# A trunk of mLSTM, GLA and SwiGLU on 8 cores: the first loads in four groups of two chunks instead of 1, 1, 2, 2, 2

**Trace summary.** The page is one execution under the profiler, slowest core; times in us unless marked ns, Lnnn a source line. Parts: engine busy times, 40 slices in busy tenths (PEclk is TensorE's granted clock), DMA queues, the critical chain, the costliest instruction groups (busy, mean ns, idle before and its releaser), DMA issues.

```text
span 809.8 us, 9618 instructions; the slowest of 8 cores (806.7 to 809.8 us)
## 1 busy us (share of the span) xinstructions
PE 795.3 (98%) x3826; PEld 665.9 (82%) x3826; DVE 476.3 (59%) x658; ACT 380.4 (47%) x519; POOL 111.6 (14%) x123
## 2 busy tenths in 40 slices
PE   8999999999999999999999999999999999999996
PEld 6888878888788888888888888888787899888885
DVE  5585368889554333333442333334669987899984
ACT  4433257876333222232112222233348776897664
POOL 0001054344220111110000011111110220000000
PEclk9999999999999999999999999999999999999999
DMA  7813220103932222322222232212324427999991
GB/s 179 275 60 150 70 87 1 53 1 85 347 136 87 97 86 99 104 78 104 104 104 104 104 103 71 91 49 104 105 100 151 139 84 249 303 339 340 337 334 42
DMA packets 18477, 110.49 MB, mean 136 GB/s; under 512 B 2176, under 2 KB 2944, under 8 KB 6400
## 3 DMA queue, kind: packets, MB, share of 16 engines
q1 hardware_dynamic: 18288, 109.85, 40.5%
q10 hardware_dynamic: 144, 0.03, 0.0%
HBM read 109.34 MB, written 0.52 MB: 136 GB/s over the span
## 4 chain that ended last, share of the span: by engine, by line
PE 87%; DVE 4%; DMA 4%; ACT 3%; issue 2%; SPq 1%; ACTq 0%; DVEq 0%
PE bank L367 86%; DMA raw<-in_w 4%; ACT w_hi L807 2%; DVE w_lo L1263 1%; SPq L336 1%; ACT decay L935 0%; PE bank L559 0%; PE bank L519 0%; DVE o_gate L1434 0%; DVE hs L1422 0%; DVE den L1414 0%; PE bank L762 0%; DVE hs L1451 0%; PE bank L705 0%; DVE hs L1425 0%
## 5 line engine op out<-in xcount | busy, mean ns | idle before, releaser
L1263 DVE TENSOR_TENSOR w_lo<-raw,w_hi 128x2048 fp32r<-128x2048 f32 (+1 forms) x87 | 195.9, 2265 | 136.4 <-ACT w_hi L807 136.2
L807 ACT CAST w_hi<-raw 128x2048 fp32r<-128x2048 f32 (+1 forms) x97 | 180.3, 1875 | 82.9 <-PE bank L367 77.0
L367 PE MATMUL bank<-hB_hi,w_hi 128*128 128x512 f32 x392 | 153.7, 392 | 0.4 <-DVE w_lo L1263 0.4
L367 PE MATMUL bank<-hB_lo,w_hi 128*128 128x512 f32 x392 | 152.5, 389 | 0.0
L367 PE MATMUL bank<-hB_hi,w_lo 128*128 128x512 f32 x384 | 149.4, 389 | 0.0
L1024 ACT ACTIVATE silu<-silu 128x512 f32<-128x512 f32 x22 | 13.9, 632 | 166.0 <-DVE silu L1512 166.0
L367 PEld LDWEIGHTS bank<-hB_hi,w_hi 128*128 128x128 f32 x392 | 73.6, 188 | 15.8 <-DVE w_lo L1263 0.5
L367 PEld LDWEIGHTS bank<-hB_lo,w_hi 128*128 128x128 f32 x392 | 73.6, 188 | 15.4 <-issue 0.2
L367 PEld LDWEIGHTS bank<-hB_hi,w_lo 128*128 128x128 f32 x384 | 72.1, 188 | 14.9
L367 PE MATMUL bank<-hA_hi,w_hi 128*128 128x512 f32 x200 | 79.1, 396 | 3.0 <-DVE w_lo L1304 1.3
L367 PE MATMUL bank<-hA_hi,w_lo 128*128 128x512 f32 x200 | 77.9, 390 | 0.0
(11 more groups left out here) (241 smaller groups left out, 1332.0 us busy)
## 6 DMA issues: line engine op xcount, KB each, us to landing
raw<-in_w SPq DMA_DIRECT2D x94, 1024.0 KB, 6.7
xT<-in_x SPq DMA_DIRECT2D x7, 512.0 KB, 9.9
raw<-in_w SPq DMA_DIRECT2D x9, 256.0 KB, 9.8
raw<-in_w_gate SPq DMA_DIRECT2D x2, 512.0 KB, 6.8
raw<-in_w SPq DMA_DIRECT2D x2, 512.0 KB, 4.1
raw<-in_w SPq DMA_DIRECT2D x6, 128.0 KB, 5.5
xT<-in_x SPq DMA_DIRECT2D x2, 256.0 KB, 5.2
w_a<-in_a SPq DMA_DIRECT2D x1, 512.0 KB, 4.4
```

Of the source, the lines that this page charges most:

```text
L367: return nc.tensor.matmul(out, lhsT, rhs, start=start, stop=stop)
L807: S.copy(w_hi[at][:, 0:w], raw[i][:, 0:w]).then_inc(w_hi_ready, 1)
L1263: V.tensor_tensor(w_lo[at][:, 0:w], raw[i][:, 0:w], w_hi[at][:, 0:w].bitcast(F32), ALU.subtract).then_inc(w_lo_ready, 1)
```

**Timings so far.**

| | before |
|---|---|
| time, median of 3 runs | 811.36 us (810.68 to 829.45) |
| time of the profiled execution | 811.56 us |
| its span, slowest core (all cores) | 809.8 us (806.7 to 809.8) |
| TensorE busy | 795.3 us, 98% of the span |
| VectorE busy | 476.3 us, 59% |
| ScalarE busy | 380.4 us, 47% |
| GpSimd busy | 111.6 us, 14% |
| moved by DMA | 110.49 MB, mean 136 GB/s |

**Computes.**

```python
def _rmsnorm(x, g):
    xf = x.astype(jnp.float32)
    y = xf * lax.rsqrt(jnp.mean(xf * xf, axis=-1, keepdims=True) + EPS)
    return (y * g.astype(jnp.float32)).astype(x.dtype)

def _mlstm_mixer(h, w_in, b_gate, head_g, w_out):
    proj = h @ w_in
    q, k, v, o, gt = jnp.split(proj, [MLSTM_QK, 2 * MLSTM_QK, 2 * MLSTM_QK + MLSTM_V,
                                      2 * MLSTM_QK + 2 * MLSTM_V], axis=-1)
    ...
    return y.astype(h.dtype) @ w_out

def _trunk(x, ...):
    for i in range(DEPTH):
        h = _rmsnorm(x, norm_mix_g[i])
        x = x + (_mlstm_mixer if i % 2 == 0 else _gla_mixer)(h, ...)
        h = _rmsnorm(x, norm_ffn_g[i])
        x = x + _swiglu(h, ffn_w_gu[i], ffn_w_down[i])
    return _rmsnorm(x, norm_final_g)
```

**Modification.** The tuple `FIRST` lists the groups as ranges of chunks. Its first two groups, of one chunk each, become one group of two, so there are 4 groups and 16 loads in place of 5 groups and 20 loads; the bytes are the same. Wherever there was one cast or one subtraction for each of chunks 0 and 1 of a slot (128 x 256), there is now one for both (128 x 512). The per-group lists of squares and of their additions, which ScalarE and VectorE work through between the splits, are cut to four entries and regrouped.

```diff
 LAST_DOWN = ((0, 512), (512, 768), (768, D))
-FIRST = ((0, 1), (1, 2), (2, 4), (4, 6), (6, 8))
+FIRST = ((0, 2), (2, 4), (4, 6), (6, 8))
 FIRST_OF = [next(i for i, (a, b) in enumerate(FIRST) if a <= k < b) for k in range(KC)]
 NFIRST = 3
 WARM = 12
@@ -879,7 +879,7 @@
                     high(0, c)
                 for slot in range(1, NFIRST):
                     first_high(slot, i)
-                for c in ((), (0,), (1, 2, 3), (4, 5), (6, 7))[i]:
+                for c in ((), (0, 1, 2), (3, 4, 5), (6, 7))[i]:
                     square(0, c)
             split(S_GATE0)
             norm_rstd(0, 7)
@@ -1318,7 +1318,7 @@
                     first_norm_low(c)
                 for slot in range(1, NFIRST):
                     first_low(slot, i)
-                for c in ((), (), (1, 2), (3, 4, 5), (6, 7))[i]:
+                for c in ((), (1, 2), (3, 4, 5), (6, 7))[i]:
                     add_square(0, c)
```

**Forecast.** The prediction took TensorE to bound the kernel, with the change acting on its first 20 us. A most likely 1.1 us from later loads passes to the end: 811.4 + 1.1 = 812.5 us, range 810.2 to 815.2.

**After the run.** New time over old: 1.0050, so close to no change.

The changed kernel takes 816.99 us (median of 5 runs, 814.19 to 907.12) against 811.36 us before. Some executions of either kernel run with a lower mean clock on a whole die, up to 907 us here, and are left out of all that follows; the others, set against those of before, give a ratio of 1.0050 with a 95% interval of 1.0027 to 1.0074. That is about 4 us slower, more than the forecast 812.5 and above the range that was given, whose upper end was 815.2.

What follows compares the result with a forecast made beforehand.

Steps and rivals of the forecast that it cites:

- what bounds the start: First 20 us: waits from a weight load issued at 5.50, landing at 17.08, to the matmul at 18.50; TensorE unbroken afterwards.
- the loss passes to the end: After the start TensorE runs nearly unbroken, so a most likely loss of 1.1 us reaches the end: 811.4 + 1.1.
- its early start: TensorE's first matmul came at 6.75 us, after 384 KB; after the change that point needs 768 KB.
- the later wait at 17 to 18.5 us: TensorE's wait ahead of the matmul at 18.50; it goes away but is paid for by later matmuls.
- The load for which TensorE had waited: Weight load of slot 1, chunks 2 and 3, landing at 17.08 us; with four fewer loads queued, it should land no later.
- the strongest way to a larger loss: Clock falls in the gap behind the warm-up; some 18 matmuls at twice the time add 4 us, giving 816.5 us.
- the largest loss in its own sum: Slots 1 and 2 of both chunks landing between 9 and 11 us costs 0 to 2 us.
- the landing of slots 1 and 2: Behind the first 6 matmuls, both loads land between 9 and 11 us, costing 0 to 2 us, most likely 1.1.
- break-even: To end at 41.4 us again, the 138 matmuls left must start by 10.4, so both loads must land by 9.0.
- The route to a faster kernel: At the start, wide packets bring both slots by 7.5 us and TensorE runs without a gap: 1.5 us back, 809.9 us.

Runs made afterwards that it cites:

- the second profile: The changed kernel run once more with no edit: mean 814.46 us over 7 runs, ratio 1.0037 to the kernel before.

**Why the prediction was wrong.**

**The main cause of the measured outcome.** The first matmuls wait for two chunks in place of one, and in that longer idle time, or within a microsecond behind it, TensorE's granted clock falls to 0.50, 1.2 GHz, on six of eight cores in one profile of the changed kernel and on seven in another; in the profile of before it never fell. At half clock a matmul starts every 0.43 us in place of 0.23, which made the first unbroken piece of matmuls 0.8 to 2.8 us longer on the cores that it struck (on one of them most of that would have been lost to late data anyway). On top, the last data of the first pair come late on the slowest core. For core 7, which set the end, the sum is closed: its last wait ended at 13.46 us, 3.06 us later than the 10.4 at which it would have broken even (the slowest core of before ended the 144 first matmuls at 41.4, and 138 of them take 31.0), and its 172 matmuls took 40.48 in place of 38.70 us, 1.8 more; together 4.9 us, which is what the first stretch lost (49.05 to 53.95 us, slowest core to slowest core) and within 0.1 us what the span lost (809.8 to 814.8 us). A repeat of the changed kernel lost 3.0 us (814.46 against 811.5 us, means); on its slowest core the data were hardly late, and 2.7 us of the loss were the clock's. With the loads of the old kernel and only TensorE's wait changed, the kernel took 817.0 us and all eight cores fell to half clock; so it is the wait, and not the wider loads. With TensorE kept busy, by 24 warm-up matmuls in place of 12 and 4 more behind the first 6 on data, the clock stayed at 1.00 and the two groupings took 812.83 and 812.41 us. How the loss divides between clock and late data is read from the traces: with the 24 warm-up matmuls alone the changed kernel kept its clock, but took 814.15 us in the mean against 814.46, a gain that is not clear of noise; the added matmuls also put its first matmul on data at 9.2 to 10.1 us, where the repeat without them had 8.6 to 10.0.

**Right: what bounds the start, and that the loss passes to the end.** The forecast said that TensorE would lose its early start, that the later wait at 17 to 18.5 us would go away and be paid for by later matmuls, and that all of it would reach the end. After the change no core waits behind 13.5 us within the first 144 matmuls on data, and the 4.9 us are there unchanged at 700 and at 760 us. The load for which TensorE had waited came no later, as forecast: on core 0 its cast began at 15.79 us in place of 17.10.

**Wrong: the clock stood outside the sum.** The forecast counted 138 matmuls at 0.2246 us, full clock, in its sum, and named a falling clock only as the strongest way to a larger loss, with 4 us, 816.5 us as its time. Its range, up to 815.2, left that case out; the largest loss in its own sum, 2 us, gives 813.4, and nothing in it leads to 815.2. The clock did fall. The reason given was that the clock was 1.00 before; but that was the clock of a kernel whose waits there were 2.4 us at most, and the change made the wait behind the warm-up as long as 4.85 us. The price was put too high, 4 us for 18 matmuls at twice the time, where the traces show 0.8 to 2.8, and its chance far too low. That 816.5 lies so near the measured 816.99 is in part luck: on the core that set the end the clock cost 1.8 us and not 4, and the late data 3.1 and not 1.1.

**Wrong: one core was costed, and the slowest of eight sets the time.** The forecast put the landing of slots 1 and 2 between 9 and 11 us, most likely at 10.1, 1.1 past break-even. By the casts that follow it came at 8.8 to 12.1 on the eight cores, with a median of 10.7 (on two of them ScalarE was busy up to then, so the loads may have landed a little sooner). The forecast was 0.6 us off the median core, but 2 us off the latest, and that one counts. Before the change the spread of arrivals did little harm: core 4, held longest for slots 1 and 2 of chunk 0 (until 10.27 us), never waited again, and the ends were 47.19 to 49.05. Behind one late wait with no gap after it there is nothing that takes the delay up, and the ends are 50.11 to 54.50.

**The route to a faster kernel.** The forecast gave 809.9 us if the wide packets brought both slots by 7.5 us. In no profile of the changed kernel were they cast before 8.3 us, and the cast of the wide slot 0 alone began at 5.9 at the earliest. On some cores that cast and the casts of the tokens kept ScalarE busy right up to the one of slots 1 and 2, so that these may have landed sooner without any use. The mildest core met in a profile of the unaltered changed kernel, with slots 1 and 2 cast from 8.5 us and its clock kept, ended its first stretch at 48.88 us, level with before.

**The two levels of the clock.** In the changed kernel a matmul of 512 columns started every 0.43 us at a granted clock of 0.50 and every 0.225 to 0.23 us at 1.00. The Trainium skill, TensorE: Matmul & The Clock Gate, section "Part 1: The HAM clock gate", says that TensorE's array clock has two states, 1.2 GHz when it has been idle and 2.4 GHz when it has been busy, and in its section "Wait — 56ns, not 53.3ns?" gives a start every 426.7 ns and 215.7 ns for 512 columns at the two. The traces agree with the first figure and lie 4 to 7% above the second.

**What to carry to other kernels.**

When a change lengthens an idle time of TensorE between warm-up and data, put the half clock in the likely case of the sum and not in its tail, even where the profile of before shows 1.00 everywhere. Warm-up matmuls have to reach the new first matmul, and any second wait behind it; when the data move, so must they. And where all cores load at once, cost the wait on the core whose data come last.

**What was not expected of the hardware.**

- The same wait may or may not lower the clock. Idle times of 1.98 and then 1.40 us left it at 1.00 on one core of the changed kernel, one of 1.92 us lowered it on another in the second profile, and one of 2.42 us in the kernel before did not. The fall also came up to a microsecond after work had begun again (about 10.5 us for a start at 9.51 on core 7).
- Twelve more warm-up matmuls did not double the warm-up. Twelve took 4.6 to 5.5 us over the cores and profiles, 24 took 7.0 to 8.6. On core 0 of the changed kernel with 24 of them, 7 instructions of the warm-up began between 5 and 6 us and 12 between 7 and 8, although the profile shows a granted clock of 1.00 in both stretches and from its first microsecond on. What slows the first of them is left open; their pace is about that of a half clock.
- Identical loads, issued in the same microsecond on cores 5, 6 and 7 (1.24 us, slot 0 of the first group), could be cast at 9.91, 7.89 and 7.42 us in one execution.
